# GLU projection beside the first adaLN tiles, by groups of four contraction chunks

## What was changed

Quads 0 to 7 of `w_in` are stored by chunk group: quads 2c and 2c + 1 hold the weights of chunk group c for all 16 GLU output tiles. `chunk_unit` multiplies one unit, four chunks for two output tiles, into two PSUM banks. ScalarE copies the sums of the first group to `part` in SBUF, and VectorE adds those of the other three. Six of the eight quads alternate with adaLN tiles 2 to 7, in the loads as on TensorE. The sixteen halves of the middle tiles are spread from unit 26 on, one every 3.25 units, over GLU's end and QKV. GLU rows all complete in the last two quads, where the convolution takes 2 taps behind each of five rows; the other 238 lie beside QKV. The square of x moves from GpSimd to ScalarE, and its sum is taken by a tree of additions.

```diff
-CONV_IN_GLU = 14
+CONV_BESIDE_GLU = 2
...
+def mid_unit(h):
+
+    return 26 + 13 * h // 4
+
+
+def mid_halves_at(u):
+
+    return [h for h in range(2 * ADA_MID) if mid_unit(h) == u]
+
+
+def mid_rows_at(u):
+
+    return [h // 2 for h in range(1, 2 * ADA_MID, 2) if mid_unit(h) == u]
...
-    ada_first = [at(f"ada_first{k}", [P, UNIT], F32, zone + (17920 if k < 2 else 37376) + 4 * UNIT * k)
+    ada_first = [at(f"ada_first{k}", [P, UNIT], F32, (act_hi_at + 27648 if k < 2 else zone + 37376) + 4 * UNIT * k)
                  for k in range(8)]
+    part = [at(f"part{j}", [P, 2, T], F32, zone + (17920 if j < CT // 2 else 62976) + 8 * T * j) for j in range(CT)]
...
+        def chunk_unit(pe, q, s):
+
+            c, j = q // CHUNK_QUADS, 4 * (q % CHUNK_QUADS) + s
+            if s == 0 and q % CHUNK_QUADS == 0:
+                pe.wait_ge(h_half if c < 3 else h_split, c + 1 if c < 3 else 1)
+            pe.wait_ge(z_free, 2 * (CT * c + j) + 2)
+            pe.wait_ge(lo_ready, 4 * q + s + 5)
+            for n in range(8):
+                k, bank = 4 * c + n % 4, 2 * (j % 2) + n // 4
+                w_h, w_l = hi[s][:, n * P:(n + 1) * P], lo[4 * (q % 2) + s][:, n * P:(n + 1) * P]
+                pe.matmul(zb[:, bank, 0:T], w_h, act_hi[:, k, :], start=(n % 4 == 0), stop=False)
+                pe.matmul(zb[:, bank, 0:T], w_h, act_lo[:, k, :], start=False, stop=False)
+                last = pe.matmul(zb[:, bank, 0:T], w_l, act_hi[:, k, :], start=False, stop=(n % 4 == 3))
+            last.then_inc(unit_used, 1)
...
+            load_ada(0)
+            load_ada(1)
+            for q in range(7):
+                load_quad(Q_GLU + q, q, w_in_d)
+                if q < 6:
+                    load_ada(q + 2)
+            load_mid(0)
+            for u in range(4 * 5, 4 * (CT + 12)):
+                for two in range(2):
+                    q, at_two = divmod(u - 1 - 2 * two, 4)
+                    if at_two == 0 and q + 2 < CT + 12:
+                        load(sp, q + 2, two, w_in_d[2 * (q + 2) + two])
+                for h in mid_halves_at(u):
+                    if h + 1 < 2 * ADA_MID:
+                        load_mid(h + 1)
...
-            pool.wait_ge(x_in, 16)
-            pool.tensor_tensor(sq[:, :, :], xT[:, :, :], xT[:, :, :], ALU.mult).then_inc(sq_ready, 1)
...
-            first_tile(0, 0)
-            first_tile(1, 1)
-
+            act.wait_ge(x_in, 16)
+            act.activation(sq[:, :, :], xT[:, :, :], ACT.Square).then_inc(sq_ready, 1)
+            ada_out(0, 0)
             act.wait_ge(consts_in, 16)
             root(vb[:, 0, 0:T], D, stat_ready, 1)
-            first_tile(2, 0)
+            ada_out(1, 1)
             first_norm(0)
-            first_tile(3, 1)
-            first_tile(4, 0)
-            first_norm(1)
             quad_hi(Q_GLU)
...
+            for q in range(6):
+                if q % 2:
+                    ada_out(q + 2, 1)
+                for s in range(4):
+                    if q < 2:
+                        act.wait_ge(unit_used, 4 * q + s + 5)
+                        act.activation(part[4 * q + s][:, :, :], zb[:, 2 * (s % 2):2 * (s % 2) + 2, 0:T], ACT.Copy) \
+                            .then_inc(part_kept, 1)
+                        act.wait_ge(part_kept, 4 * q + s + 1)
+                        act.sem_inc(z_free, 2)
+                    split_hi(act, Q_GLU + q + 1, s)
+                    if s == 0 and q % 2:
+                        first_norm(q // 2 + 1)
+                    if s == 0 and q % 2 == 0:
+                        ada_out(q + 2, 0)
+                if q == 3:
+                    act.dma_start(glu[:, :, GW_P:GW], glu0_d[:, :, GW_P:GW]).then_inc(glu0_in, 16)
+
+            def mid_rows(u):
+
+                for i in mid_rows_at(u):
+                    ada_out(ADA_FIRST + i, i % 2)
 
             for j in range(CT):
-                b = j % 2
-                next_hi(Q_GLU, j)
+                q, s = 6 + j // 4, j % 4
+                split_hi(act, Q_GLU + q + 1, s)
+                act.wait_ge(part_added, 2 * CT + j + 1)
                 act.wait_ge(glu_ready, j + 1)
-                act.activation(sig[:, :], zb[:, 2 * b + 1, 0:T], ACT.Sigmoid).then_inc(sig_ready, 1)
-                mid_row(j)
+                act.activation(sig[:, :], part[j][:, 1, :], ACT.Sigmoid).then_inc(sig_ready, 1)
+                mid_rows(4 * q + s)
...
+            first_tile(0)
             pe.wait_ge(consts_in, 16)
...
+            pe.wait_ge(sq_summed, 1)
+            pe.matmul(vb[:, 0, 0:T], ones, rs[:, :], start=True, stop=True).then_inc(stat_ready, 1)
+            ada_quad(ada_first, 1, 1, 0)
+            turn_row(0, 0)
+            ada_quad(ada_first, 1, 1, 1)
+            turn_row(1, 1)
+            for q in range(6):
+                if q % 2:
+                    first_tile(q + 2)
+                for s in range(4):
+                    chunk_unit(pe, Q_GLU + q, s)
+                    if s == q % 2 ^ 1:
+                        turn_row(q + 2, q % 2)
+                    if s == 0 and q % 2 == 0:
+                        first_tile(q + 2)
+
+            def mid_beside(u):
+
+                for h in mid_halves_at(u):
+                    ada_quad(ada_mid * 2, ADA_FIRST + h // 2, h // 2 % 2, h % 2)
+                for i in mid_rows_at(u - 1):
+                    turn_row(ADA_FIRST + i, i % 2)
+
+            for q in range(6, 8):
+                for s in range(4):
+                    chunk_unit(pe, Q_GLU + q, s)
+                    mid_beside(4 * q + s)
...
-            def rope_beside(j):
+            def beside_qkv(j):
 
                 def after(s):
-                    if s % 2 and 0 <= j - 2 < H:
+                    if j == 11:
+                        scores(s)
+                    elif s % 2 and 0 <= j - 2 < H:
                         rope_turn(2 * (j - 2) + s // 2)
+                    mid_beside(4 * (Q_QKV + j) + s)
 
                 return after
...
+            for j in range(12):
+                project(pe, Q_QKV + j, j % 2, 2 * (GLU_PAIRS + j), after=beside_qkv(j))
...
-            dve.tensor_reduce(rs[:, :], sq[:, :, :].rearrange("p k t -> p t k"), AX_X, ALU.add).then_inc(sq_summed, 1)
-            take_mods(0, 0)
-            take_mods(1, 1)
+            for n in (8, 4, 2):
+                mark(dve.tensor_tensor(sq[:, 0:n, :], sq[:, 0:n, :], sq[:, n:2 * n, :], ALU.add))
+                settle()
+            dve.tensor_tensor(rs[:, :], sq[:, 0, :], sq[:, 1, :], ALU.add).then_inc(sq_summed, 1)
             dve.wait_ge(x_in, 16)
             inverse_rms(1)
             mark(dve.tensor_tensor(hF[:, :, :], xT[:, :, :], over(rs[:, :], KC), ALU.mult))
+            take_mods(0, 0)
+            take_mods(1, 1)
...
+            def add_part(q, s):
+
+                j = 4 * (q % CHUNK_QUADS) + s
+                if q == 2 and s == 0:
+                    dve.wait_ge(part_kept, CT)
+                dve.wait_ge(unit_used, 4 * q + s + 5)
+                if q >= 4:
+                    dve.wait_ge(part_added, 4 * (q - 4) + s + 1)
+                dve.tensor_tensor(part[j][:, :, :], part[j][:, :, :], zb[:, 2 * (s % 2):2 * (s % 2) + 2, 0:T],
+                                  ALU.add).then_inc(part_added, 1)
+                dve.wait_ge(part_added, 4 * (q - 2) + s + 1)
+                dve.sem_inc(z_free, 2)
+
+            for q in range(6):
+                for s in range(4):
+                    if q >= 2:
+                        add_part(q, s)
+                    if s == 1 and q % 2:
+                        normed_lo(q // 2 + 1, 0, 0)
+                    split_lo(dve, Q_GLU + q + 1, s)
+                    if s == 0 and q % 2:
+                        take_mods(q + 2, 1)
+                        first_norm(q // 2 + 1)
+                    if s == 1 and q % 2 == 0:
+                        take_mods(q + 2, 0)
...
-                b = j % 2
-                mid_mods(j)
-                next_lo(Q_GLU, j)
+                q, s = 6 + j // 4, j % 4
+                mid_mods(4 * q + s)
+                add_part(q, s)
+                split_lo(dve, Q_GLU + q + 1, s)
                 dve.wait_ge(sig_ready, j + 1)
                 row = glu[:, j:j + 1, :]
-                dve.tensor_tensor(row[:, :, HIST:GW_P], zb[:, 2 * b:2 * b + 1, 0:SEQ],
+                dve.tensor_tensor(row[:, :, HIST:GW_P], part[j][:, 0:1, 0:SEQ],
                                   sig[:, 0:SEQ].unsqueeze(1), ALU.mult).then_inc(z_half, 1)
                 new = row[:, :, GW_P:GW].rearrange("p c (b w) -> p (c b) w", b=DB)[:, :, HIST:GW_S]
                 if j == 0:
                     dve.wait_ge(glu0_in, 16)
-                dve.tensor_tensor(new, zb[:, 2 * b, SEQ:T].rearrange("p (b s) -> p b s", b=DB),
+                dve.tensor_tensor(new, part[j][:, 0, SEQ:T].rearrange("p (b s) -> p b s", b=DB),
                                   sig[:, SEQ:T].rearrange("p (b s) -> p b s", b=DB), ALU.mult) \
                     .then_inc(glu_ready, 1)
-                dve.wait_ge(glu_ready, j + 2)
```

(83 more changed lines are left out.)

## What the kernel has to compute

```python
ada = (silu(c) @ w_ada + b_ada)            # 24 tiles of 512 columns
mods = split(ada, 6)
h = rmsnorm(x, norm1_g) * (1 + mods[1]) + mods[0]   # needs the first 8 tiles
z = h @ w_in                                # 2048 -> 1024 a, 1024 gate, 3 x 1024 q, k, v
glu = a * sigmoid(gate)
conv_raw = depthwise_conv(glu, width 31)
# dilated attention on rope(q), rope(k), v; layer norm and swish on conv_raw
x = x + (1 + mods[2]) * (concat(conv_y, attn) @ w_out)
x = x + (1 + mods[5]) * peer(rmsnorm(x) * (1 + mods[4]) + mods[3])   # most of the time
```

## Where the time went without the edit

| what | value |
|---|---|
| timed runs, us | 2202.05, 2203.46, 2205.08 |
| span of the profiled execution, us | 2202.3 |
| PE busy, us (share) | 2137.6 (97%) |
| VectorE busy, us (share) | 1653.2 (75%) |
| ScalarE busy, us (share) | 912.7 (41%) |
| chain that ended last | PE 89%, DMA 5%, DVE 4% |
| DMA wait for w_ada (`ada_first`) on that chain | 3% |

### Its profile

How to read it: one execution, slowest core, us unless ns; L and a number is a source line. 1 busy time by engine, 2 the same in 40 slices (tenths; PEclk the granted TensorE clock), 3 DMA queues, 4 the chain that set the end, 5 groups by cost and what they waited for, 6 DMA issues and landing times.

```text
span 2202.3 us, 37014 instructions
## 1 busy us (share of the span) xinstructions
PE 2137.6 (97%) x14950; PEld 1891.5 (86%) x14950; DVE 1653.2 (75%) x2620; ACT 912.7 (41%) x1091; POOL 384.3 (17%) x341
## 2 busy tenths in 40 slices
PE   7899999899999999999999999999999999999996
PEld 1499888778889999999998998898899899899996
DVE  3269777744457799888888888888888887876686
ACT  1332323453353228544444444344444444444444
POOL 1044001200000018111212222221222221211000
PEclk9999999999999999999999999999999999999998
DMA  9957666688854446688899899999999999988753
GB/s 399 417 225 296 262 262 256 255 330 323 344 221 141 154 165 257 244 325 319 323 369 370 347 382 362 357 362 366 379 359 363 373 358 355 373 333 298 282 208 120
DMA packets 113330, 673.47 MB, mean 306 GB/s; under 512 B 12336, under 2 KB 13744, under 8 KB 50320
## 3 DMA queue, kind: packets, MB, share of 16 engines
q1 hardware_dynamic: 77184, 444.63, 52.7%
q0 software_dynamic: 33648, 219.49, 25.9%
q10 hardware_dynamic: 2336, 7.05, 0.8%
HBM read 649.17 MB, written 21.95 MB: 305 GB/s over the span
## 4 chain that ended last, share of the span: by engine, by line
PE 89%; DMA 5%; DVE 4%; ACT 1%; issue 1%; SPq 0%; POOL 0%; DVEq 0%; ACTq 0%
PE vb L1757 18%; PE vb L1742 15%; PE vb L1759 7%; PE vb L1744 7%; PE zb L570 6%; PE zb L572 5%; PE zb L571 5%; PE vb L1794 4%; PE zb L1684 3%; DMA ada_first<-in_w_ada 3%; PE vb L1708 2%; PE vb L1327 2%; PE zb L1782 2%; PE vb L1756 1%; PE vb L1574 1%; DVE lo L510 1%
## 5 line engine op out<-in xcount | busy, mean ns | idle before, releaser
L505 ACT ACTIVATE hi<-raw_two 128x1024 fp32r<-128x1024 f32 x624 | 655.5, 1058 | 916.8 <-PE vb L1757 213.1
L510 DVE TENSOR_TENSOR lo<-raw_two,hi 128x1024 fp32r<-128x1024 f32 x624 | 765.2, 1232 | 340.5 <-ACT hi L505 335.7
L1742 PE MATMUL vb<-act_hl,hi 128*128 128x416 f32 x1728 | 524.1, 369 | 0.0
L1757 PE MATMUL vb<-w_rest,hi 128*128 128x416 f32 x1440 | 464.8, 367 | 0.0
L1744 PE MATMUL vb<-act_hl,lo 128*128 128x208 f32 x1620 | 419.6, 259 | 0.0
L1742 PEld LDWEIGHTS vb<-act_hl,hi 128*128 128x128 f32 x1728 | 318.4, 188 | 36.0 <-issue 28.2
L1759 PE MATMUL vb<-w_rest,lo 128*128 128x208 f32 x1200 | 310.1, 258 | 0.0
L1744 PEld LDWEIGHTS vb<-act_hl,lo 128*128 128x128 f32 x1620 | 309.0, 191 | 0.2
L570 PE MATMUL zb<-act_hl,hi 128*128 128x288 f32 x960 | 287.8, 300 | 0.4 <-DVEq L2035 0.4
L571 PE MATMUL zb<-act_hl,hi 128*128 128x288 f32 x960 | 282.6, 294 | 0.0
L572 PE MATMUL zb<-act_hl,lo 128*128 128x288 f32 x960 | 282.2, 294 | 0.0
(11 more groups left out here) (314 smaller groups left out, 2753.3 us busy)
## 6 DMA issues: line engine op xcount, KB each, us to landing
raw_two<-in_v SPq DMA_DIRECT2D x128, 1024.0 KB, 7.6
raw_two<-in_u SPq DMA_DIRECT2D x112, 1024.0 KB, 7.2
raw_two<-in_w_in SPq DMA_DIRECT2D x40, 1024.0 KB, 9.5
ada_first<-in_w_ada SPq DMA_DIRECT2D x64, 512.0 KB, 8.7
ada_mid<-in_w_ada SPq DMA_DIRECT2D x64, 512.0 KB, 5.2
ada_late<-in_w_ada SPq DMA_DIRECT2D x64, 512.0 KB, 7.4
raw_two<-in_w_out SPq DMA_DIRECT2D x16, 1024.0 KB, 6.4
raw_two<-in_w_q SPq DMA_DIRECT2D x16, 1024.0 KB, 4.8
```

The costliest lines, as they stand in the source:

```text
L505: act.activation(hi[s][:, :], raw[4 * (q % 2) + s], ACT.Copy).then_inc(hi_ready, 1)
L510: dve.tensor_tensor(lo[4 * (q % 2) + s][:, :], raw[4 * (q % 2) + s], hi[s][:, :].bitcast(F32), ALU.subtract) \
L1742: last = pe.matmul(out[:, 0:2 * ND], w_h, act_hl[:, k, :, 0:ND], start=(k == 0), stop=(k == KC - 1))
L1757: last = pe.matmul(out[:, 0:2 * ND], v_h, w[:, e % 2, :, :], start=(e == 0), stop=(e == GI - 1))
```

## On the chip

The kernel now needs 0.61% less time.

The kernel with the change takes 2188.78 us (median of five runs, 2187.65 to 2197.01) against 2203.46 us before; the ratio is 0.9939 with a 95% interval from 0.9927 to 0.9951, so it is 11 to 16 us faster.

A forecast was written before the change was run, and what follows sets the result against it. Memory was taken to bound the kernel up to about 100 us, then TensorE. QKV 30 us earlier, less 9 us for halves, gains some 20 us; VectorE takes 10 us: 2193 us, 8 times in 10 between 2179 and 2205.

The forecast's parts named there:

- the main mechanism: Before QKV: GLU quads start at an estimated 40 us, between first adaLN tiles where TensorE idles; QKV would begin 30 us earlier.
- VectorE as the limit of QKV: In QKV: moved taps make a quad cost VectorE 18.5 us against a 17.2 us step; eight to eleven quads lose 10 us.
- the end of GLU: Six quads with first tiles, 105 us, 6 us for late tiles, two more quads 30 us: GLU ends near 181 us.
- bound by memory up to about 100 us: Kernel before, early part: the chain waits some 9.9 us for w_ada between adaLN tiles, with TensorE having little else to do.
- late tiles: In the stage of quads alternating with first tiles: 6 us added for tiles arriving late, one slot set being loaded behind use.
- Four middle halves come back behind it: Behind GLU: four middle adaLN halves with their row turns return to the chain, costing 9 us.
- the prediction's sum: Interleaved stage, by TensorE's work: a quad with a first tile is about 17.5 us, six make 105 us.

## Afterwards

### Why the prediction was right, and which term of it was wrong

The prediction was 2193 us, and 2188.8 us were measured, 14.7 us less than before where 10.5 were forecast. The direction and the main mechanism were right. One step, VectorE as the limit of QKV, was wrong, and the end of GLU was forecast too early. These two errors have opposite signs: 25.3 us were gained up to QKV instead of 30, and 2.3 us lost to VectorE in QKV instead of 10. That the number came within 4.2 us is in part luck.

**The main cause: quads in TensorE's idle time beside the first adaLN tiles.** The prediction had the kernel before bound by memory up to about 100 us. The trace shows the chain waiting for `w_ada` up to 76 us; from 80 to 100 us TensorE was busy for 19.85 of 20 us, already with the first units of two quads, and from 100 to 110 us the chain ran over ScalarE and VectorE for the norm. Now the first quad starts at 40.2 us, as forecast (40 us), and two quads with two tiles take 34.8 to 35.9 us (forecast 35 us, and 6 us for late tiles in all six; TensorE waited 0.8 us there). QKV starts at 185.2 us instead of 210.5. With the overlap alone undone (all first tiles, then all GLU quads), the kernel took 2215.69 us, 26.9 us more, and QKV started at 211.8 us. The overlap is thus worth 27 us in the changed kernel, more than the whole gain, as what follows takes a part back.

**Four middle halves come back behind it.** Four halves of the middle adaLN tiles that stood beside GLU now stand beside QKV, which was forecast with 9 us and held. QKV starts 25.3 us earlier, the last middle row is turned 14.0 us earlier; the difference of 11.3 us is four halves with their turns (about 9 us) and TensorE's wait of 2.3 us for VectorE behind QKV's first quad. With 64 convolution taps left out this wait was gone, and the same difference was 8.8 us.

**What failed: "VectorE becomes the limit there, and eight to eleven quads lose about 1 us each, 10 us."** This was the cost of the convolution taps moved from beside GLU to beside QKV. QKV lost those 2.3 us and no more, and they come from GpSimd too: the 19 taps behind its first quad took 15.2 us beside GpSimd, and 7.6 us, with no such wait, when GpSimd's sample convolution was left out. The term was mis-sized: 20 taps for each quad at the mean of 541 ns. That mean came from 118 to 400 us of the kernel before, where a part of the taps ran beside GpSimd, and it counts the overlap of successive taps twice. By busy time over count a tap costs 69.7 / 174 = 0.40 us in the middle of QKV and a split 44.2 / 37 = 1.2 us, so a quad with its 20 taps, four splits and two ropes (2.6 us) costs VectorE 8.0 + 4.8 + 2.6 = 15.4 us, below the 17.2 us of TensorE's step, not 18.5. With 64 taps left out, the middle of QKV, which takes 113.33 us in the changed kernel, took the same 113.33 us.

**What the prediction did not see: VectorE beside GpSimd at the end of GLU.** The GLU stage was forecast to end near 181 us and ended at 185.2. Its first six quads were over near 148 us (157.73 us, the start of the first middle half, less three units of 3.2 us), some 3 us before the forecast; the last two with their two halves took 37 us instead of 30. All GLU rows now complete within two quads, and GpSimd's sample convolution for all eight follows in one stretch, 155 to 218 us. The change also moved one operand of the GLU product from PSUM to SBUF. Before, the products lay some 6 to 17 us apart, mostly in GpSimd's pauses; the two that started while GpSimd worked, at 125.8 and 135.9 us, took 0.41 us like the others. Now they took 427 to 2421 ns. TensorE waited 3.4 us for an adaLN row whose copy stands in ScalarE's order behind a sigmoid that waits for VectorE, and the granted clock from 180 to 200 us was 0.87. With GpSimd's sample convolution left out, the products took 421 ns, the clock stayed at 1.00, QKV started 6.4 us earlier and the kernel took 2183.35 us, 5.4 us less. No run put the operand back into PSUM, so what the move alone and what the bunching alone costs is not shown.

The Trainium skill (SBUF — State Buffer, SBUF: two separate sides) says that a VectorE instruction with two SBUF inputs shares a port pair with a GpSimd instruction that reads SBUF, and that whoever starts first keeps it for the whole instruction. The traces agree: the longest product started at 171.52 us, while one of GpSimd's ran from 170.95 to 173.66 us, and ended at 173.94 us, so it took 2421 ns where 421 are enough; the additions into the partial sums, with one operand in PSUM, took 746 ns beside GpSimd and 752 ns without.

**The earlier norm is part of the gain only with the overlap.** With the square of x back on GpSimd and its sum back in one reduction, the first quad started 6.5 us later and the kernel took 2195.39 us, 6.6 us more. Behind the first unit nothing of the delay was made up, and TensorE waited 0.8 us in all while quads and first tiles alternated. So TensorE set the pace of that stage, as the prediction's sum assumed, and not memory. Without the overlap the earlier norm gave nothing: the kernel with the overlap undone kept it and was slower than the kernel before.

**Open:** the last 2.4 us of the difference of the profiled spans lie behind QKV, no experiment was aimed at them, and single runs of the changed kernel differ by more.

### What to carry to other kernels

Where a stage waits for memory with TensorE idle, a contraction split by the groups in which its input becomes ready, with partial sums kept in SBUF, can fill the idle time; once it is filled, each microsecond by which the first group is ready earlier counts in full. For the load of an engine take busy time over count from an undisturbed stretch, not the mean duration of one instruction. When work is bunched, or an operand of VectorE moves from PSUM to SBUF, look at which GpSimd work falls beside it.

### What the runs showed of the hardware that I had not expected

After TensorE's wait of 3.4 us at 174 to 178 us its 288-column matmuls start 0.24 us apart up to 185.2 us, at a granted clock of 0.50 (180 to 184 us), and 0.13 us apart from there on, at 1.00 (186 to 190 us): the lower and the higher of its two clock levels (1.2 and 2.4 GHz). The unit of 24 matmuls behind the wait took 5.8 us instead of 3.2, so a wait of 3.4 us cost about 6 us; with GpSimd's work left out QKV started 6.4 us earlier. The first unit of the first quad shows the same behind a wait of 7.2 us: 0.24 us apart from 40.6 to 45.2 us. The Trainium skill describes such a slowdown after idle time (TensorE: Matmul & The Clock Gate, HAM oscillation — how this bites in real kernels); the trace shows the drop after one wait.
